# The last sums made on TensorE, and the samples' rows first and on two column tiles in the output projection

**Trace summary.** One profiled execution on the slowest core, in us unless ns is written; L12 is line 12 of the kernel. 1 busy time (PEld: TensorE's weight loads), 2 busy tenths in 40 slices (PEclk: granted clock), 3 DMA queues, 4 the chain that ended last, 5 costly groups with the idle time before them and its releaser, 6 DMA issues.

```text
span 1347.4 us, 21857 instructions
## 1 busy us (share of the span) xinstructions
PE 1120.7 (83%) x9267; PEld 779.1 (58%) x9267; DVE 442.2 (33%) x817; ACT 238.4 (18%) x413; POOL 113.5 (8%) x97
## 2 busy tenths in 40 slices
PE   7999989998989989998999827898878778777730
PEld 4888867777678878876864324444434434444410
DVE  5200013775647657333323262111111111111137
ACT  4000010244321111120101101212111111111101
POOL 0300000000000000000001101111111111111104
PEclk9999999999999999997999958999999999999975
DMA  9432242222221012164454056899999999999941
GB/s 326 134 123 78 68 142 79 63 71 70 55 59 47 27 50 59 26 212 149 169 211 176 32 219 275 365 426 424 424 426 425 423 428 425 425 426 424 414 193 63
DMA packets 48477, 290.82 MB, mean 216 GB/s; under 512 B 9491, under 2 KB 11605, under 8 KB 35594
## 3 DMA queue, kind: packets, MB, share of 16 engines
q1 hardware_dynamic: 43234, 281.41, 53.6%
q0 software_dynamic: 5184, 8.54, 1.7%
HBM read 274.98 MB, written 24.23 MB: 222 GB/s over the span
## 4 chain that ended last, share of the span: by engine, by line
PE 62%; DMA 24%; DVE 6%; ACT 3%; issue 2%; DVEq 2%; POOL 0%; POOLq 0%; SPq 0%; ACTq 0%
PE psum L692 60%; DMA arena<-in_e_up 22%; DVE arena L1477 3%; PE psum L697 2%; ACT arena L1234 2%; DVE arena L1480 2%; DMA arena<-in_p_abm 0%; DMA arena<-in_w_in 0%; DVEq L2099 0%; POOL arena L2112 0%; DVEq L2044 0%; DMA arena<-scratch_x,arena 0%; DMA arena<-in_w_mem_kv 0%; DVE arena L1495 0%; DVEq L1496 0%
## 5 line engine op out<-in xcount | busy, mean ns | idle before, releaser
L692 PE MATMUL psum<-arena 64*64 64x64 f32 (+8 forms) x8760 | 1054.9, 337 | 153.0 <-ACT arena L1234 36.3
L692 PEld LDWEIGHTS psum<-arena 64*64 64x64 f32 (+4 forms) x8760 | 725.3, 151 | 461.6 <-issue 159.4
L1477 DVE TENSOR_TENSOR arena<-arena,psum 128x256 f32<-128x256 f32 (+3 forms) x136 | 74.6, 549 | 504.1 <-PE psum L692 359.5
L1234 ACT ACTIVATE arena<-psum 128x512 f32<-128x512 f32 (+11 forms) x144 | 88.2, 635 | 807.8 <-PE psum L697 413.6
L1477 DVE TENSOR_TENSOR arena<-arena 128x1024 f32<-128x1024 f32 (+17 forms) x168 | 129.8, 784 | 32.6 <-PE psum L692 8.0
L697 PE MATMUL psum<-arena 128*128 128x128 f32 (+5 forms) x507 | 73.9, 279 | 21.3 <-DMA arena<-scratch_x,arena 7.1
L697 PEld LDWEIGHTS psum<-arena 128*128 128x128 f32 (+5 forms) x507 | 54.2, 145 | 53.4 <-issue 31.8
L2112 POOL TENSOR_TENSOR arena<-arena 128x1024 f32<-128x1024 f32 (+1 forms) x15 | 40.9, 2735 | 508.9 <-DVE arena L1477 508.9
L2157 POOL DMA_INDIRECT arena<-scratch_x,arena x32 | 34.0, 1063 | 414.8 <-DVE arena L2060 363.6
L1477 DVE TENSOR_TENSOR arena<-psum,arena 128x256 f32<-128x256 f32 (+4 forms) x85 | 47.1, 565 | 65.7 <-PE psum L692 61.5
L1480 DVE SCALAR_TENSOR_TENSOR arena<-arena 128x520 f32<-128x520 f32 (+7 forms) x72 | 47.1, 667 | 11.1 <-DMA arena<-scratch_ya 7.1
(11 more groups left out here) (111 smaller groups left out, 186.5 us busy)
## 6 DMA issues: line engine op xcount, KB each, us to landing
arena<-in_e_gate SPq DMA_DIRECT2D x32, 2048.0 KB, 26.0
arena<-in_e_up SPq DMA_DIRECT2D x32, 2048.0 KB, 26.5
arena<-in_e_down SPq DMA_DIRECT2D x31, 2048.0 KB, 26.0
arena<-in_w_in SPq DMA_DIRECT2D x46, 512.0 KB, 4.0
scratch_gates<-arena SPq DMA_DIRECT2D x24, 260.0 KB, 4.2
arena<-scratch_gates SPq DMA_DIRECT2D x8, 780.0 KB, 4.7
arena<-in_p_abm SPq DMA_DIRECT2D x8, 640.0 KB, 5.8
scratch_x<-arena SPq DMA_DIRECT2D x8, 512.0 KB
```

What stands on the lines that cost most here:

```text
L692: return pe.matmul(out, a, b, start=start, stop=stop)
L1234: return act.activation(out, a, ACT.Copy)
L1477: return v.tensor_tensor(out, a, b, op)
```

**Starting point.**

| what | value |
|---|---|
| time, median of 3 runs | 1345.07 us |
| the profiled execution's own time | 1349.2 us |
| its span in the trace | 1347.4 us |
| busy in the span: TensorE, VectorE, ScalarE, GpSimd | 83%, 33%, 18%, 8% |
| chain that ended last, shares: TensorE, DMA, VectorE, ScalarE | 62%, 24%, 6%, 3% |
| TensorE in 749 to 754 us and in 782 to 805 us: busy, granted clock | 5.00 of 5 us at 1.00; 1.70 of 23 us at 0.50 |
| DMA in 880 to 1280 us | 424 GB/s, busy share 1.01 |
| 1296 to 1348 us: TensorE, VectorE, ScalarE, GpSimd busy | 0.00, 34.67, 7.55, 14.63 us |
| projection record, 128 rows x 512 columns / 8 rows x 512 columns, mean | 593 ns / 592 ns |

**Reference program.**

```python
ALPHA = (2.0 * DEPTH) ** 0.25
LN_EPS = 1e-5

def layer_norm(x, g, b):
    xf = x.astype(jnp.float32)
    mu = jnp.mean(xf, axis=-1, keepdims=True)
    var = jnp.mean(jnp.square(xf - mu), axis=-1, keepdims=True)
    y = (xf - mu) * lax.rsqrt(var + LN_EPS) * g.astype(jnp.float32) + b.astype(jnp.float32)
    return y.astype(x.dtype)
...
    return merged @ p['w_o'], wkv_new, shift_new, k_buf, v_buf
...
        xp = layer_norm(ALPHA * xp + hp, ln1_g[l], ln1_b[l])
        xp = layer_norm(ALPHA * xp + hier_moe(xp, *moe_w), ln2_g[l], ln2_b[l])
...
        xs = layer_norm(ALPHA * xs + hs, ln1_g[l], ln1_b[l])
        xs = layer_norm(ALPHA * xs + hier_moe(xs, *moe_w), ln2_g[l], ln2_b[l])
```

**Change tried.** In the output projection the samples come first. Their two halves go to partitions 0 to 7 and 64 to 71 of one bank, the eight products of the halves alternating; VectorE moves the second half down to partition 0 before the residual. Stores of the normalised rows, turns and logits follow the same order. Before the experts VectorE makes eight diagonal matrices of the gates. Behind the experts TensorE adds each prompt tile (`x1` times identity) and its two results (`yk` times diagonal) in the banks, one after the other; statistics and scaling read the banks. The samples keep their sums on VectorE. The last LayerNorm's offset moves from GpSimd to VectorE.

```diff
         def tile_at(pas, t):
-            return (t - 1) % Q if pas == 2 else t
+            return (t - 1) % Q if pas else t
...
+                    if t == NT:
                         for c in range(KD):
-                            last = mm(bank(2 * (t % 2) + h, 512)[0:n, :], MG[:, c, t * P:t * P + n], wo[h][:, c, :], c == 0, c == KD - 1)
+                            for h in range(2):
+                                last = mm(bank(0, 512)[h * 64:h * 64 + B, :], MG[:, c, T:N], wo[h][:, c, :], c == 0, c == KD - 1)
+                    else:
+                        for h in range(2):
+                            for c in range(KD):
+                                last = mm(bank(2 * (step % 2) + h, 512), MG[:, c, t * P:t * P + P], wo[h][:, c, :], c == 0, c == KD - 1)
...
+            pe.wait_ge(s["route_step"], 4)
+            for t in range(NT):
+                for h in range(2):
+                    mm(bank(2 * t + h, 512), ident, x1[:, t, h * 512:h * 512 + 512], True, False)
+            for t in range(NT):
+                pe.wait_ge(s[f"tile{t}_in"], 32)
+                for h in range(2):
+                    for k in range(2):
+                        last = mm(bank(2 * t + h, 512), dg[:, k, t, :], yk[:, t, k, h * 512:h * 512 + 512], False, k == 1)
+                last.then_inc(s["table_made"], 1)
...
+                        src = bank(2 * i, D) if tail and i < NT else x[0:n, i, :]
+                        act.activation(x[0:n, i, :], src, ACT.Identity, bias=nmr[0:n, i, :],
                                        scale=rstd[0:n, i, :]).then_inc(scaled, 1)
...
+                        src = bank(2 * i, D) if tail and i < NT else x[0:n, i, :]
                         for h in range(2):
-                            v.bn_stats(st6[0:n, i, h, :], x[0:n, i, h * 512:(h + 1) * 512])
+                            v.bn_stats(st6[0:n, i, h, :], src[:, h * 512:(h + 1) * 512])
...
                         tt(x[0:n, i, :], x[0:n, i, :], gb[0:n, 0, :], ALU.mult).then_inc(s["ln_gained"], 1)
+                        if tail:
+                            v.drain()
+                            tt(x[0:n, i, :], x[0:n, i, :], gb[0:n, 1, :], ALU.add).then_inc(s["x_normed"], 1)
...
+                if t == NT:
+                    v.tensor_copy(hmove[0:B, :], bank(0, 512)[64:64 + B, :])
+                    v.drain()
+                    stt(x1[0:B, NT, 512:D], x1[0:B, NT, 512:D], ALPHA, hmove[0:B, :], ALU.mult, ALU.add)
+                    stt(x1[0:B, NT, 0:512], x1[0:B, NT, 0:512], ALPHA, bank(0, 512)[0:B, :], ALU.mult, ALU.add).then_inc(s["h_used"], 1)
...
+            for k in range(2):
+                for t in range(NT):
+                    ts(dg[:, k, t, :], ident, pgate[:, k, t, :], ALU.mult)
...
+            v.drain()
+            v.sem_inc(s["route_step"], 1)
+
             def expert_sum(t, at):
-                n = rows(t)
-                xt = x1[0:n, t, :]
-                if at == 0:
-                    v.wait_ge(s["ln2_in"], 32)
-                v.wait_ge(s[f"tile{t}_in"], 32)
+                if t < NT:
+                    v.wait_ge(s["table_made"], t + 2)
+                    return
+                v.wait_ge(s["ln2_in"], 32)
+                v.wait_ge(s[f"tile{NT}_in"], 32)
+                xt = x1[0:B, NT, :]
                 for k in range(2):
-                    stt(xt, yk[0:n, t, k, :], pgate[0:n, k, t, :], xt, ALU.mult, ALU.add)
+                    stt(xt, yk[0:B, NT, k, :], pgate[0:B, k, NT, :], xt, ALU.mult, ALU.add)
                     v.drain()
...
-            layer_norm(x1, 2, expert_sum, 1)
+            layer_norm(x1, 2, expert_sum, 1, tail=True)
...
-            offset(x1, 2)
```

More of the change, by code:

```diff
@@ L340, in build @@
         ptmp = view(ZSo + 4160, N)
+        hmove = view(ZSo + 4160, 512)
         MG = view(ZSo, KD, N)
@@ L397, in build @@
         yk = view(Fo, T5, 2, D)
+        dg = view(C0 + CAT["cos"][0], 2, NT, P)
+        assert CAT["sin"][0] + CAT["sin"][1] >= CAT["cos"][0] + 2 * NT * P
         assert E2o + 2 * EW <= ZSo + SF * N
@@ L616, in _ @@
             sp.dma_start(eg[1], wg[1]).then_inc(s["ew1g_in"], 16)
-            for t in range(Q):
-                sp.wait_ge(s["x_normed"], Q + t + 1)
+            for step in range(Q):
+                t = tile_at(1, step)
+                sp.wait_ge(s["x_normed"], Q + step + 1)
                 sp.dma_start(X["x1"][t * P:t * P + rows(t), :], x1[0:rows(t), t, :]).then_inc(s["x1_spilled"], 16)
@@ L1090, in _, with logits @@
             pe.wait_ge(s["out_in"], 80)
-            def logits(u):
-                pe.wait_ge(s["x1T_ready"], u + 1)
+            def logits(step):
+                u = tile_at(1, step)
+                pe.wait_ge(s["x1T_ready"], step + 1)
                 for c in range(KD):
@@ L1097, in _ @@
             pe.wait_ge(s["gate_out"], N_GATE)
-            for t in range(Q + 1):
-                if t < Q:
-                    n = rows(t)
-                    if t >= 2:
-                        pe.wait_ge(s["h_used"], t - 1)
-                    for h in range(2):
-                        for c in range(KD):
-                            last = mm(bank(2 * (t % 2) + h, 512)[0:n, :], MG[:, c, t * P:t * P + n], wo[h][:, c, :], c == 0, c == KD - 1)
+            for step in range(Q + 1):
+                if step < Q:
+                    t = tile_at(1, step)
+                    if step >= 2:
+                        pe.wait_ge(s["h_used"], step - 1)
+                    if t == NT:
+                        for c in range(KD):
+                            for h in range(2):
[4 more added lines that the diff above has]
+                                last = mm(bank(2 * (step % 2) + h, 512), MG[:, c, t * P:t * P + P], wo[h][:, c, :], c == 0, c == KD - 1)
                     last.then_inc(s["h_made"], 1)
-                if t >= 1:
-                    u = t - 1
+                if step >= 1:
+                    u = tile_at(1, step - 1)
                     n = rows(u)
-                    pe.wait_ge(s["x_normed"], Q + u + 1)
-                    if u >= 1:
-                        pe.wait_ge(s["x1T_ready"], u)
+                    pe.wait_ge(s["x_normed"], Q + step)
+                    if step >= 2:
+                        pe.wait_ge(s["x1T_ready"], step - 1)
                     for c in range(KD):
@@ L1116, in _ @@
                     last.then_inc(s["x1_turned"], 1)
-                if t >= 2:
-                    logits(t - 2)
+                if step >= 2:
+                    logits(step - 2)
             logits(Q - 1).then_inc(s["logits_made"], 1)
@@ L1236, in _, with layer_norm @@
             eps = const("eps")
-            def layer_norm(x, pas, lag, before=None, after=None):
+            def layer_norm(x, pas, lag, before=None, after=None, tail=False):
                 scaled = s["x_scaled" if pas == 0 else "ln_scaled"]
@@ L1250, in layer_norm @@
                         act.wait_ge(s["ln_rs"], pas * Q + u + 1)
-                        act.activation(x[0:n, i, :], x[0:n, i, :], ACT.Identity, bias=nmr[0:n, i, :],
+                        src = bank(2 * i, D) if tail and i < NT else x[0:n, i, :]
+                        act.activation(x[0:n, i, :], src, ACT.Identity, bias=nmr[0:n, i, :],
                                        scale=rstd[0:n, i, :]).then_inc(scaled, 1)
@@ L1433, in _, with x1_turned @@
                     gate_sigmoids(q, i)
-            def x1_turned(t):
+            def x1_turned(step):
+                t = tile_at(1, step)
                 n = rows(t)
-                act.wait_ge(s["x1_turned"], t + 1)
+                act.wait_ge(s["x1_turned"], step + 1)
                 copy(x1T[:, :, t * P:t * P + n], bank(4, KD, P)[:, :, 0:n]).then_inc(s["x1T_ready"], 1)
@@ L1468, in _ @@
             extra_blocks(act, extra_act)
-            layer_norm(x1, 2, 1)
+            layer_norm(x1, 2, 1, tail=True)
         @block.vector
@@ L1485, in ts, with layer_norm @@
                 return v.tensor_scalar(out, a, s1, s2, op0, op1)
-            def layer_norm(x, pas, before, lag):
+            def layer_norm(x, pas, before, lag, tail=False):
                 for t in range(Q + 2 * lag):
@@ L1895, in residual @@
             def residual(t, at):
-                n = rows(t)
-                v.wait_ge(s["h_made"], t + 1)
-                stt(x1[0:n, t, :], x1[0:n, t, :], ALPHA, bank(2 * (t % 2), D)[0:n, :], ALU.mult, ALU.add).then_inc(s["h_used"], 1)
+                v.wait_ge(s["h_made"], at + 1)
+                if t == NT:
[3 more added lines that the diff above has]
+                    stt(x1[0:B, NT, 0:512], x1[0:B, NT, 0:512], ALPHA, bank(0, 512)[0:B, :], ALU.mult, ALU.add).then_inc(s["h_used"], 1)
+                else:
+                    stt(x1[:, t, :], x1[:, t, :], ALPHA, bank(2 * (at % 2), D), ALU.mult, ALU.add).then_inc(s["h_used"], 1)
                 v.drain()
```

**Forecast.** On the chain that ends last, TensorE was taken to bound the output projection and a VectorE chain the tail. 1345.1 - 6.9 (projection) - 10.6 (tail) = 1327.6; predicted 1327.5 us, range 1321 to 1335.

**After the run.** Run time went down by 1.2%.

The kernel after the change takes 1329.47 us, the median of 4 runs (1327.49 to 1335.64), against 1345.56 us for the kernel before beside them (4 runs). The ratio is 0.988, 95% interval 0.984 to 0.992, so 16.1 us less. The profiled execution took 1327.49 us, with a span of 1325.7 us. It is the fastest of the four, while the profiled execution of before (1349.2 us) lay above its median: the spans differ by 21.7 us, and 3.9 of them stand ahead of the output projection, where the change has nothing (it starts at 692.08 us before and at 688.18 after). Stages are therefore compared from their own starts.

The account below looks back on a forecast made before the run.

Parts of the forecast that it names:

- The tail's size: Behind the experts: with sums on TensorE and the offset on VectorE, VectorE ends near 1331 us, 10.6 earlier.
- The projection's term: Output projection: the samples' halves run side by side on two column tiles, 13.8 to about 7 us, 6.9 saved.
- Pass-through: Experts: their 424 GB/s weight stream starts behind routing, so the projection's 6.9 us saving should pass through whole.
- The clock rival: Tail: TensorE's clock falls after experts, identity and diagonal products double; if projection's saving is also swallowed, about 1346 us; no separate chance.

**Why the prediction was right, and where two of its terms were off.**

The prediction was 1327.5 us (1321 to 1335), from a saving of 6.9 us in the output projection and 10.6 in the tail. Measured were 1329.47 us, 16.1 less than before. The mechanism of both savings held. One term was too large and one was missing, and that these two cancel is luck.

- **The main cause.** The tail behind the experts is a chain on VectorE, and it lost work (the gate-weighted sums, now TensorE's) and GpSimd's additions beside it. With the tail's part alone the kernel took 1329.66 us against 1345.78. From the end of the last expert's products to the last instruction it was 46.7 us before and 35.9 after, and the end behind that shrank from 5.8 to 3.1 us: 13.5 us. The projection gave another 4.4 us by its stage: with that part alone the kernel took 1341.85 us, 3.9 less.
- **The tail's size was right.** Forecast was an end 10.6 us earlier; the stage is 10.8 us shorter (46.7 to 35.9). Diagonal products came at 3.5 us a tile, forecast 3.4, and VectorE's work behind them took about 1.8 us of statistics and small steps (forecast 2.0) and 2.4 to 2.5 us of gain and offset a tile. Both halves of the edit are needed. With the offset moved to VectorE but the sums left there the stage took 42.4 us. With the sums on TensorE but the offset left on GpSimd it took 38.8, of which 1.3 are a lower clock of TensorE in that run.
- **Why the offset's move pays.** VectorE now does 1.2 us more per tile, yet is done sooner. Before, a sum took 3.21 us beside GpSimd's addition and 1.28 alone, and a gain took a mean of 1.75 us; with the offset on VectorE the gain takes 1.22. The Trainium skill says in "SBUF — State Buffer", section "SBUF: two separate sides", that VectorE with two SBUF inputs and a GpSimd instruction that reads SBUF take turns as on an exclusive lock, for the whole instruction. The traces agree (SBUF is the on-chip memory that their lines call arena). With the sums on TensorE and the offset on GpSimd, a VectorE step of 128x1 with two inputs took 2.29 us instead of 0.16 and ended with the addition that had started before it (1321.19 and 1321.18 us). In the same trace a reciprocal of 128x1, with one input, took 0.11 us within an addition. In the kernel before, GpSimd's addition took 3.31 us in place of 2.34 where VectorE's sum had started first.
- **A term that was missing.** Once the last instruction of VectorE or GpSimd is done, the program needs 5.8 us with the offset on GpSimd (before, projection's part alone, and sums on TensorE with the offset on GpSimd) and 3.0 to 3.1 us with it on VectorE (after, tail's part alone, samples last, and sums on VectorE). These 2.7 us were not forecast. They come from the drain that closes GpSimd's queue: in the three traces with the offset on GpSimd it ends 5.5 us behind the last addition, and in the four others it is 5.5 us long by itself. With the offset on GpSimd it closes the program (over at 1347.2 us of a span of 1347.4 before the change). With it on VectorE the drain was over at 1297.4 us of 1325.7, and what is left behind VectorE's last instruction is chiefly the store of the last tile, 2.2 us of waiting. Why the drain takes 5.5 us is open.
- **The projection's term was mis-sized: 6.9 us forecast, 4.4 measured.** The step that failed is that a saving in the products reaches routing whole; the price of putting the samples first was taken as nothing. The column tiles did what was read from the experts' products (32 records of 256 columns in 3.70 us): the samples' products took 7.06 us, 6.9 less. But the samples also went first, and the last tile is now one of 128 rows. Its turn and logits are behind everything else, and TensorE's granted clock is 0.50 there, behind 6.1 us of waiting for the last LayerNorm: 1.97 and 6.69 us, against 1.04 and 4.63 with the 8 samples last. With the samples last on column tiles these were 1.04 and 4.63 again, the stage was 83.7 us in place of 85.2, and the kernel took 1326.04 us. (Of the 3.0 us won in turn and logits, 0.9 go to the samples' residual in three pieces, which is on the chain there, and 0.6 to products that end later.)
- **Pass-through was right.** The prediction let the experts hand on an earlier start whole. From the last logits to the last expert's products it was 513.3 us before and 513.4 after, and 513.5 to 514.1 in the five variants that were run. The full stream of weights (424 GB/s) did not swallow the earlier start; that this is because the stream starts behind routing itself is the prediction's argument, and no run tests it apart.
- **The clock rival did not occur.** That TensorE would do the sums at half clock was named as the strongest way to no gain; the granted clock was 1.00 from 1287.9 to 1311.6 us. It is a real risk, though: with the offset left on GpSimd it was 0.59 in the first 3.3 us of the diagonal products and 0.89 in the mean over all of them, which then took 15.7 us in place of 14.0.
- **The total.** The two misses, 2.5 us too much and 2.7 too little, cancel by luck: stage by stage the traces differ by 655.3 - 637.5 = 17.8 us, forecast 17.5. The medians differ by 16.1, with an interval of about 11 to 22 us. The start of the projection, ahead of which no kernel differs from another, lay at 691.9 and 692.1 us in the two traces with the old projection and at 688.2 to 690.1 in the five with the new one. Where this comes from is open. Part of it is scatter that builds up earlier: one and the same group of products starts at 511.6 us before and 509.1 after the change, and at 513.6 with the tail's part alone.

**What to carry to other kernels.**

When a chain on VectorE is the end of a program, count what GpSimd does beside its two-input steps as VectorE's own work, let GpSimd's last instruction lie well ahead of the end, and let an idle TensorE make scaled sums as identity and diagonal products in the banks, as long as its operands are ready while its clock is still up. When tiles are reordered, ask which tile is last: its small steps are exposed and ran at half clock here, so the smallest tile belongs there. Compare stages from their own starts when medians of a few runs scatter by more than the parts in question.

**What the runs showed of the hardware that was not expected.**

- The drain that closes GpSimd's queue takes 5.5 us behind its last instruction. Moving the last work off GpSimd shortened the program's end by 2.7 us, in four kernels against three, with the same 512 KB store behind it.
- A 2.41 us wait of TensorE ahead of the first diagonal product left the clock at 1.00, and one of 1.97 us in another kernel was followed by 0.59 in the first 3.3 us of products and by 1.00 about 6 us after their start; idle times of this length went either way, and what decides it is not shown.
- With the clock at 0.50 in both, 32 logits records cost 6.69 us for two tiles of 128 rows and 4.63 us for one of 128 and one of 8: the loads of the stationary operand were busy for 6.52 of 6.70 us and for 4.30 of 4.60. An estimate from these: with only 36 moving columns, that load sets the pace. No run tests it apart.
